# Second attention of a two-block model: heads worked in pairs instead of one by one

## The edit

Two heads are one step, cut into three parts j = 0, 1, 2 (two query tiles and the context). In each part the two heads' scores go out alternately, one on rows 0 to 63 of the array and one on rows 64 to 127, into two PSUM banks; four banks (the three and the one that the modulations use) give two sets, so part j+2 waits for the exponentials of part j. VectorE takes maxima, ScalarE exponentials, by part. The multiplication by the shares moves to GpSimd. The third transposed tile of each head is copied by VectorE, the other two by ScalarE. The first three tiles of `w_o` are begun with seven of their eight inputs ahead of the last pair's output, and finished behind it. One of the two late modulations is read before the attention.

```diff
+        def score_bank(i, j, s):
+            n = 2 * ((3 * i + j) % 2) + s
+            return aux[:, n, :] if n < AUX else modp[:]
+        def prob_slot(i, j, s):
+            return p2[:, (6 * i + 2 * j + s) % 9, :]
...
 GpSimd
+            for i in range(AT_PAIRS):
+                pool.wait_ge(sig("shares2"), 2 * i + 1)
+                for s in range(2):
+                    for n in range(2):
+                        p = prob_slot(i, n, s)
+                        ins = pool.tensor_scalar(p, p, stat2[:, 5, 2 * i + s, n:n + 1], None, ALU.mult)
+                    ins.then_inc(sig("probs2"), 1)
+                pool.wait_ge(sig("shares2"), 2 * i + 2)
+                for s in range(2):
+                    for n in range(2):
+                        p = prob_slot(i, 2, s)[:, n * L:(n + 1) * L]
+                        ins = pool.tensor_scalar(p, p, stat2[:, 5, 2 * i + s, 2 + n:3 + n], None, ALU.mult)
+                ins.then_inc(sig("probs2"), 1)
 ScalarE
+            def exps(i, j):
+                act.wait_ge(sig("maxima2"), 3 * i + j + 1)
...
+                for s in range(2):
+                    h = 2 * i + s
+                    for n, cols in ((j, slice(0, 2 * L)),) if j < 2 else ((2, slice(0, L)), (3, slice(L, 2 * L))):
+                        ins = act.activation(prob_slot(i, j, s)[:, cols], score_bank(i, j, s)[:, cols], ACT.Exp, ...)
+                ins.then_inc(sig("exps2"), 1)
+            for i in range(AT_PAIRS + 1):
+                for j in range(3):
+                    if i < AT_PAIRS:
+                        exps(i, j)
+                    if i > 0 and j < 2:
+                        turned_out(i - 1, j, (0, 1))
 VectorE
-                    for n, (part, cols) in enumerate(((0, slice(0, 2 * L)), (1, slice(0, 2 * L)),
-                                                      (2, slice(0, L)), (2, slice(L, 2 * L)))):
-                        p = p2[:, h % 3, part, cols]
-                        ins = ts(p, p, stat2[:, 5, h, n:n + 1], None, ALU.mult)
-                    ins.then_inc(sig("probs2"), 1)
+            modulations(dve, own, 6, 1)
+            for i in range(AT_PAIRS + 1):
+                if i < AT_PAIRS:
+                    pair_maxima(i, 0)
+                if i > 0:
+                    shares(i - 1, 1)
+                if i < AT_PAIRS:
+                    pair_maxima(i, 1)
+                if i > 1:
+                    output_parts(i - 2)
+                if i < AT_PAIRS:
+                    pair_maxima(i, 2)
+                    shares(i, 0)
+                if i > 0:
+                    for s in range(2):
+                        tile = turned_tile(i - 1, s, 2)
+                        full(dve, "lin", tile)
+                        frees(dve.tensor_copy(turned_slot(i - 1, s, 2), lin[:, tile % RING, :]), "lin", tile)
 TensorE
+            def pair_scores(i, j):
+                if 3 * i + j >= 2:
+                    pe.wait_ge(sig("exps2"), 3 * i + j - 1)
+                if j < 2:
+                    cut = slice((1 - j) * P, (2 - j) * P)
+                    for s in range(2):
+                        q, k = half(q2[:, i], s), half(k2[:, i // 4], s)
+                        mm(score_bank(i, j, s), q[:, j * P:(j + 1) * P], k, start=True, stop=False)
...
+                ins.then_inc(sig("scores2"), 1)
+            def turned(i, s, parts):
+                pe.wait_ge(sig("probs2"), 3 * i + 1 + (2 if parts == (2,) else s))
...
+            for i in range(AT_PAIRS + 1):
+                if i < AT_PAIRS:
+                    pair_scores(i, 0)
+                if i > 0:
+                    turned(i - 1, 0, (0, 1))
+                if i < AT_PAIRS:
+                    pair_scores(i, 1)
+                if i > 1:
+                    pair_output(i - 2)
+                if i > 0:
+                    turned(i - 1, 1, (0, 1))
+                if i < AT_PAIRS:
+                    pair_scores(i, 2)
+                if i > 0:
+                    turned(i - 1, 0, (2,))
+                    turned(i - 1, 1, (2,))
...
-            for n in range(8):
-                taken(pe, "lin", output_tile(n))
-            split_linear("w_o", KT, lambda kt: (hn_hi[:, kt, :], out_lo[:, kt, :]), 2 * L)
+            w_o_part(0, range(KT - 1))
+            pair_output(AT_PAIRS - 1)
+            for n in range(1, 3):
+                w_o_part(n, range(KT - 1))
+            for n in range(3):
+                w_o_part(n, range(KT - 1, KT))
+            for n in range(3, KT):
+                split_unit("w_o", n, KT, lambda kt: (hn_hi[:, kt, :], out_lo[:, kt, :]), 2 * L)
```

More of the change, by code:

```diff
@@ L69 @@
 SLOT = 2 * KT * P
+AT_PAIRS = AT_HEADS // 2
 STEPS = 4
@@ L81 @@
     ("ev_in", 18), ("glu", 8), ("ev_out", 8), ("od_ki", 1), ("od_in", 24), ("od_out", 8),
-    ("qkv", 12), ("attn", 3 * AT_HEADS + 8), ("w_o", 8), ("ffn0a_in", 2 * FH), ("ffn0a_out", 8), ("ffn0b_in", 2 * FH),
+    ("qkv", 12), ("attn", 3 * AT_HEADS + AT_HEADS // 2), ("w_o", 8), ("ffn0a_in", 2 * FH), ("ffn0a_out", 8), ("ffn0b_in", 2 * FH),
     ("ffn0b_out", 8), ("ssm_dt", 1), ("ssm_in", 48),
@@ L91 @@
     ("out1", 8),
-    ("norm2", 2), ("rope", 5), ("v_tok2", 2), ("attention", 3 * AT_HEADS), ("norm3", 2),
[1 row of a table added]
     ("norm4", 2), ("ssm_rows", 1), ("bc_tok", 4), ("bx_tok", 4), ("xc_tok0", 2), ("xc_tok1", 2), ("states0", 2),
@@ L352, in program @@
         mask_b2 = mem.take(P).bitcast(BF16).rearrange("p (a b) -> p a b", a=2)
-        p2 = mem.take(3, 3, 2 * L)
+        p2 = mem.take(9, 2 * L)
         mem.at = 22528 + HN
-        pt2 = mem.take(3, 3, 2 * L)
+        pt2 = mem.take(9, 2 * L)
         mem = Memory(arena, 22528 + HN)
@@ L430, in taken, with turned_slot, turned_tile, output_tile @@
             eng.wait_ge(sems_[tile % n], turns + (tile // n + 1))
[L432 to L440, removed]
+        def score_bank(i, j, s):
[3 more added lines that the diff above has]
+            return p2[:, (6 * i + 2 * j + s) % 9, :]
+        def turned_slot(i, s, n):
+            return pt2[:, (6 * i + (2 * s + n if n < 2 else 4 + s)) % 9, :]
+        def turned_tile(i, s, n):
+            before = 1 if i else 0
+            return lin_of["attn"] + max(7 * i - 1, 0) + (4 + s + before if n == 2 else s * (2 + before) + n)
+        def output_tile(i):
+            return lin_of["attn"] + min(7 * i + 8, 7 * AT_PAIRS - 1)
         def cb_tile(g):
@@ L758, in second_block_scalar @@
                    lambda n: v_tok2[:, 2 * n:2 * n + 2, :].rearrange("p a b -> p (a b)"))
-            for i in range(AT_HEADS + 2):
-                if i < AT_HEADS:
-                    act.wait_ge(sig("maxima2"), i + 1)
-                    for n, (part, cols) in enumerate(((0, slice(0, 2 * L)), (1, slice(0, 2 * L)),
-                                                      (2, slice(0, L)), (2, slice(L, 2 * L)))):
[L765 to L781, removed]
@@ L782, in second_block_scalar @@
-            full(act, "lin", output_tile(7))
+            def exps(i, j):
+                act.wait_ge(sig("maxima2"), 3 * i + j + 1)
+                heads = slice(2 * i, 2 * i + 2)
+                if j > 0:
+                    tiles = slice(0, 2) if j == 1 else slice(2, 4)
+                    act.activation(stat2[:, 3, heads, tiles], stat2[:, 3, heads, tiles], ACT.Exp)
+                for s in range(2):
+                    h = 2 * i + s
+                    for n, cols in ((j, slice(0, 2 * L)),) if j < 2 else ((2, slice(0, L)), (3, slice(L, 2 * L))):
+                        ins = act.activation(prob_slot(i, j, s)[:, cols], score_bank(i, j, s)[:, cols], ACT.Exp,
+                                             scale=AT_SCALE, bias=stat2[:, 1, h, n:n + 1],
+                                             accum_out=stat2[:, 2, h, n:n + 1])
+                ins.then_inc(sig("exps2"), 1)
@@ new lines, in turned_out @@
+            def turned_out(i, s, parts):
+                for n in parts:
+                    tile = turned_tile(i, s, n)
+                    full(act, "lin", tile)
+                    frees(act.activation(turned_slot(i, s, n), lin[:, tile % RING, :], ACT.Copy), "lin", tile)
+            for i in range(AT_PAIRS + 1):
[4 more added lines that the diff above has]
+                        turned_out(i - 1, j, (0, 1))
+                if 5 <= i < 8:
+                    weights_hi(act, "w_o", i - 5)
@@ L783, in second_block_scalar @@
+            full(act, "lin", turned_tile(AT_PAIRS - 1, 1, 2))
             weights_hi(act, "w_o", 3)
@@ new lines, in second_block_vector, with pair_maxima @@
+            modulations(dve, own, 6, 1)
+            def pair_maxima(i, j):
+                heads = slice(2 * i, 2 * i + 2)
+                dve.wait_ge(sig("scores2"), 3 * i + j + 1)
+                for s in range(2):
+                    h, bank = 2 * i + s, score_bank(i, j, s)
+                    if j < 2:
+                        own.mark(dve.tensor_reduce(stat2[:, 0, h, j:j + 1], bank, AX_X, ALU.max))
+                    else:
```

(101 more changed lines are left out.)

## What the kernel has to compute

```python
def softmax_with_sink(logits, sink):
    full = jnp.concatenate([logits, jnp.broadcast_to(sink, logits.shape[:-1] + (1,))], axis=-1)
    return jax.nn.softmax(full, axis=-1)[..., :-1]

def attention_mixer(h, hc, w_qkv, w_o, sinks, cos, sin, with_ctx_out):
    ...
    def block(n):
        ...
        s_ctx = jnp.einsum('bqgrd,bkgd->bgrqk', qb, kc).astype(F32) * scale
        s_win = jnp.einsum('bqgrd,bkgd->bgrqk', qb, kb).astype(F32) * scale
        s_win = jnp.where(valid, s_win, -jnp.inf)
        p = softmax_with_sink(jnp.concatenate([s_ctx, s_win], axis=-1), sink).astype(v.dtype)
        return (jnp.einsum('bgrqk,bkgd->bqgrd', p[..., :C], vc)
                + jnp.einsum('bgrqk,bkgd->bqgrd', p[..., C:], vb))
    ...
    y = o @ w_o
    ...
    sc = jnp.einsum('bqgrd,bkgd->bgrqk', qc, kc).astype(F32) * scale
    pc = softmax_with_sink(sc, sink).astype(vc.dtype)
    oc = jnp.einsum('bgrqk,bkgd->bqgrd', pc, vc).reshape(b, C, Q_DIM)
    return y, oc @ w_o
```

## Baseline

| what | us |
|---|---|
| time before, median of 3 runs (lowest to highest) | 1649.93 (1643.41 to 1653.74) |
| the profiled execution's own time, and its span | 1642.69, 1640.9 |
| busy in the span: TensorE, VectorE, ScalarE, GpSimd | 1536.1, 755.4, 599.6, 207.0 |
| second attention in the trace: first score matmul, last scores done, first `w_o` matmul | 464.5, 574.2, 592.4 |
| one pair of heads in its steady stretch | 13.1 to 13.7 |

### Profiler output for the unedited kernel

One profiled execution on the slowest core, in us unless ns is written; L12 is line 12 of the kernel. 1 busy time (PEld: TensorE's weight loads), 2 busy tenths in 40 slices (PEclk: granted clock), 3 DMA queues, 4 the chain that ended last, 5 costly groups with the idle time before them and its releaser, 6 DMA issues.

```text
span 1640.9 us, 22685 instructions
## 1 busy us (share of the span) xinstructions
PE 1536.1 (94%) x9424; PEld 1282.3 (78%) x9424; DVE 755.4 (46%) x1208; ACT 599.6 (37%) x1126; POOL 207.0 (13%) x195
## 2 busy tenths in 40 slices
PE   7998999899979989999999998799999899999997
PEld 6887789677835566788888886578898689899997
DVE  6762145334157735323322333766664872345453
ACT  4343244325126635222122223442344560343342
POOL 2000285011000001111001112000000130021111
PEclk9799999899969999999999998899999998999998
DMA  7413554775200014223322231222352242645451
GB/s 233 145 53 107 208 182 152 301 283 224 77 1 0 27 52 179 77 87 106 107 98 95 71 111 57 103 103 84 122 180 77 82 177 77 256 172 190 169 178 38
DMA packets 36109, 206.84 MB, mean 126 GB/s; under 512 B 4952, under 2 KB 9480, under 8 KB 14888
## 3 DMA queue, kind: packets, MB, share of 16 engines
q1 hardware_dynamic: 33344, 200.11, 33.6%
q10 hardware_dynamic: 1848, 2.52, 0.8%
q0 software_dynamic: 816, 2.78, 0.5%
HBM read 202.76 MB, written 2.62 MB: 125 GB/s over the span
## 4 chain that ended last, share of the span: by engine, by line
PE 85%; DVE 6%; ACT 4%; DMA 3%; issue 1%; POOL 1%; SPq 1%; ACTq 0%; DVEq 0%; POOLq 0%
PE lin L1679 17%; PE lin L1681 17%; PE lin L1680 17%; PE lin L1646 8%; PE lin L1791 3%; PE aux L2021 2%; PE modp L1717 2%; PE lin L2044 2%; DMA ring<-ada_in 1%; PE lin L2200 1%; PE aux L2027 1%; PE aux L1733 1%; PE lin L1662 1%; PE lin L1663 1%; PE aux L2117 1%
## 5 line engine op out<-in xcount | busy, mean ns | idle before, releaser
L592 DVE TENSOR_TENSOR w_split<-ring,w_split 128x1024 fp32r<-128x1024 f32 (+1 forms) x140 | 186.4, 1336 | 365.3 <-ACT w_split L587 365.0
L587 ACT ACTIVATE w_split<-ring 128x1024 fp32r<-128x1024 f32 (+1 forms) x140 | 158.1, 1133 | 412.2 <-PE lin L1681 379.5
L1679 PE MATMUL lin<-hn_hi,w_split 128*128 128x512 f32 (+1 forms) x792 | 274.4, 346 | 5.3 <-DVE w_split L592 3.5
L1681 PE MATMUL lin<-hn_hi,w_split 128*128 128x512 f32 (+1 forms) x792 | 274.1, 346 | 0.0
L1680 PE MATMUL lin<-hn_lo,w_split 128*128 128x512 f32 (+1 forms) x728 | 249.1, 342 | 0.0
L1679 PEld LDWEIGHTS lin<-hn_hi,w_split 128*128 128x128 f32 x792 | 150.8, 190 | 23.8 <-issue 5.8
L1681 PEld LDWEIGHTS lin<-hn_hi,w_split 128*128 128x128 f32 x792 | 150.8, 190 | 18.0
L1680 PEld LDWEIGHTS lin<-hn_lo,w_split 128*128 128x128 f32 x728 | 138.9, 191 | 15.7
L1679 PE MATMUL lin<-hn_hi,w_split_ssm 128*128 128x512 f32 (+2 forms) x392 | 134.6, 343 | 17.1 <-DVE w_split_ssm L592 11.0
L1680 PE MATMUL lin<-hid_split,w_split 128*128 128x512 f32 (+1 forms) x416 | 143.2, 344 | 0.0
L1680 PE MATMUL lin<-hn_lo,w_split_ssm 128*128 128x512 f32 (+2 forms) x392 | 133.6, 341 | 0.0
(11 more groups left out here) (382 smaller groups left out, 2712.4 us busy)
## 6 DMA issues: line engine op xcount, KB each, us to landing
ring<-ada_in SPq DMA_DIRECT2D x48, 1024.0 KB, 5.0
ring<-ssm_in_in SPq DMA_DIRECT2D x24, 1024.0 KB, 4.8
ring<-od_in_in SPq DMA_DIRECT2D x12, 1024.0 KB, 4.9
ring<-ffn0a_in_in SPq DMA_DIRECT2D x11, 1024.0 KB, 4.9
ring<-ffn0b_in_in SPq DMA_DIRECT2D x11, 1024.0 KB, 4.8
ring<-ffn1a_in_in SPq DMA_DIRECT2D x11, 1024.0 KB, 4.9
ring<-ffn1b_in_in SPq DMA_DIRECT2D x11, 1024.0 KB, 4.8
ring<-ev_in_in SPq DMA_DIRECT2D x9, 1024.0 KB, 13.5
```

The source lines that it names most:

```text
L587: act.activation(parts[:, 0], w, ACT.Copy).then_inc(sig("w_high"), 1)
L592: dve.tensor_tensor(parts[:, 1], w, parts[:, 0].bitcast(F32), ALU.subtract).then_inc(sig("w_low"), 1)
L1679: mm(lin[0:m, tile % RING, 0:width], hi, x_hi, start=kt == 0, stop=False)
L1681: ins = mm(lin[0:m, tile % RING, 0:width], lo, x_hi, start=False, stop=kt == kts - 1)
```

## Expected

TensorE was taken to bound the steady attention, then a loop over the engines of about 11.3 us a pair. Gains of 13 to 15 us over some seven pairs and 9 at the ends made 24 less: 1626 us, 1610 to 1641.

## Measured

About level: a run takes 0.41% less time than it did.

| | before | after |
|---|---|---|
| median of 20 runs, us | 1645.43 | 1639.64 |
| ratio (95% interval) | | 0.9959 (0.9946 to 0.9972) |
| profiled execution: its time, its span, us | 1642.69, 1640.9 | 1638.0, 1636.2 |
| TensorE busy, us | 1536.1 | 1512.4 |
| GpSimd busy, us | 207.0 | 286.7 |

The kernel is 0.4% faster, where 24 us (1.5%) were forecast. TensorE lost 24 us of work, but a pair of heads takes a microsecond longer than before. (Before the change a pair is read from the start of one output to that of the fifth after it, 499.42 to 566.58 us; after the change from one reciprocal to the fifth after it, 498.96 to 571.05. Before the change four of the five pairs took 13.1 to 13.5 us and one 14.4.)

A forecast was written before the change was run, and what follows sets the result against it.

The forecast's parts named there:

- The halves of the array overlap: Scores on the two halves of the array's rows overlap, so a pair's scores fall from 7.0 us to 3.8 to 5.1.
- A loop over TensorE, VectorE and GpSimd sets the pair: In the steady part, TensorE's work falls to 9.5 to 10.7 us and a loop over the engines of about 11.3 us sets the pair.
- the terms named: Loop parts: transposes 0.97 twice, score part 1.65, output 2.74, context scores 1.2, maxima and shares about 2.05, two GpSimd multiplications.
- A GpSimd multiplication at 0.65 us: In the pair's loop, each of two GpSimd multiplications was priced like a GpSimd cast of the same 512 columns, 0.65 us.
- The branch that allowed for a dearer GpSimd: In the pair's loop, GpSimd at 1.3 us a multiplication would give about 1635 us; no chance of its own was given.
- TensorE's clock: put at nothing in the sum: Risk: waits for GpSimd inside each pair halve the clock, 10 us of work takes 20, time near 1675 us; no own chance.
- VectorE has room: In the steady pairs, VectorE's and ScalarE's work of 7 to 8 us a pair fits.
- The ends give 9 us: The tail loses most of 6.6 us of waiting, the projection covers the last output's wait, the start shortens: 9 us together.
- 13 to 15 us were forecast: Gain in the steady part from the shorter loop, over some seven pairs: 13 to 15 us.

## Review

### Why the prediction was wrong in size

The cause of the small gain is the multiplication on GpSimd. It stands in the loop that sets a pair of heads, it takes 1.55 us for 512 columns, and with the wait that it makes TensorE's clock falls to half. A run in which GpSimd only copied the same tiles, so that the shares are left out of the result, took 1607.7 us against 1642.8 before the change on the same chip; the changed kernel itself took 1639.6 against 1645.4, 0.9959 of before. GpSimd's price is its own and not VectorE's doing: the four multiplications from 527.25 to 533.41 us took 1.56 us each for the first two and 1.52 for the last two, and VectorE worked beside the first two and was idle from 530 us on. The two shares of the loss were taken apart: with extra matmuls that held the clock up while GpSimd stayed slow, a pair took 12.47 us, against 14.42 as changed and 10.51 with the copies. So the clock costs 1.95 us a pair and GpSimd's price 1.96.

- **The halves of the array overlap: right.** At the full clock two heads' f32 scores of 512 columns take 1.06 us together, where one head's took 1.05 before; a pair's scores with their masks fall from 7.0 to about 3.7 us (1.28 twice and 1.09), just under the low end of the 3.8 to 5.1 that was forecast. The Trainium skill, in "TensorEngine Tiling (Array Packing)", section "Tiling Modes", says that different tiles of the array can run matmuls in parallel, and the trace agrees with that 1.06 us. With the heads' scores issued one after the other, each with its mask, the same kernel took 1661 us.
- **A loop over TensorE, VectorE and GpSimd sets the pair: right, in its order.** The chain of waits runs through the transposes, the score part, the output, the other transposes, the context scores, maxima, shares and multiplications. Its length was put too high at the price that was assumed: the terms named add up to 10.9 us, the forecast went on with 11.3, and with copies on GpSimd a pair took 10.51, the score part 1.28 of it instead of the 1.65 assumed. With copies at 0.59 us, about the price that the forecast took, the kernel gained 35 us and not 24.
- **A GpSimd multiplication at 0.65 us: wrong, and the main step that failed.** The price was taken from a cast on the same engine with the same 512 columns. A copy is indeed that cheap (1.18 us for two), but a multiplication by one number per partition takes 1.55 us, so the two in the loop take 3.12 us and not 1.3. At that price and at the full clock a pair takes 12.47 us, only 1 us under the 13.43 of before. The branch that allowed for a dearer GpSimd stopped at 1.3 us and gave 1635 us. The Trainium skill, in "GPSIMD Engine Reference", section "Engine selection", sends elementwise work to VectorE and calls GpSimd's one-input operations roughly line-rate: the trace agrees with the first (0.48 us for the same multiplication on VectorE, 1613.5 us in all); the second fits the copy's 0.59 us here and not the 1.55 us of this multiplication.
- **TensorE's clock: put at nothing in the sum, which was the second step that failed.** It was named only as a risk, one that would hold the clock at half through the stage, near 1675 us. What happened lies between: TensorE waited 2.97 to 3.51 us for GpSimd in each of the five steady pairs, the clock stood at 0.50 in the work that followed, and then it came back. The eight transposes took 1.97 us instead of 1.09, the output up to 3.71 instead of 2.74. The sum should have held some of it, since the kernel before showed the same at its end: a wait of 3.72 us and then an output of 4.35 us. A long wait is not the whole rule of these falls: with the heads' scores one after the other a wait of 1.83 us was followed by one, with the copies a wait of 1.0 us was not, and before the change there was one with no wait over 0.40 us ahead of it.
- **VectorE has room: right, and it was the better place.** It worked 8.0 us a pair, as forecast. With the multiplications left on VectorE a pair took 10.56 us and the kernel 1613.5 us, VectorE being then the limit at 9.65 busy in 10 us.
- **The ends give 9 us: about right in size, by luck.** The forecast took it mostly from the tail, where TensorE waited 6.6 us before; about 5 of them stayed, 4.8 in one wait for GpSimd ahead of its last transposes. It was the start that gave most: from the first score to the first output that VectorE splits it took 37.7 us before and 28.2 after. From the start of the last output's split to the last addition of squares for the next normalization it took 47.3 and then 40.7 us; 4.9 us of that were the projection's first matmuls, which now stand ahead of the last output. That makes 9.5 + 6.6 - 4.9 = 11.2 us. All of the measured gain comes from there; the stretch between the first and the last split, for whose pairs 13 to 15 us were forecast, lost 3.2: its five steady pairs lost 4.9 together, what follows them won 1.8. In the profiled executions the changed kernel began this attention 2.4 us later, 2.05 us of that behind code that is the same in both, so that 5.7 us were left at the end of the stretch.
- **The measured time lies inside the range of 1610 to 1641 us, and that is luck too.** The multiplication and the clock cost about 27 us over seven pairs (1.96 and 1.95 us each), where the range left 15 above 1626. About 12 came back from elsewhere: 0.8 us a pair from a loop that was otherwise shorter than summed, 2 from the ends, and 4.5 from the time before, which was 1645.4 us in 20 runs and not the 1649.9 of three.

### What to carry to other kernels

Price an operation from the same operation on the same engine, not from its neighbour: a copy and a multiplication differ by 2.6 times on GpSimd here, and an error of 0.9 us in one operation of a loop over several engines, which stands there twice, goes into every turn of it. Freeing the busiest engine paid here only down to the next loop, and the waits that then appeared on TensorE cost twice, once as waits and once as the lower clock after them. Where such a wait can't be removed, it is worth testing whether extra matmuls on TensorE that fill it make the kernel faster.

### What the runs showed of the hardware that was not expected

- GpSimd: an in-place f32 multiplication by a column of numbers takes 1.55 us for 128x512 and 0.91 for 128x256 (in rows of four); an in-place f32 copy of 128x512 takes 0.59. VectorE does the same 128x512 multiplication in 0.48.
- Three extra matmuls a pair made the kernel faster, 0.9890 of before against 0.9959, by holding the granted clock at 1.00 where it had fallen to 0.50 after each wait.
- Two heads' f32 matmuls on rows 0 to 63 and 64 to 127, into two PSUM banks, overlap: four instructions take 1.06 us where two took 1.05. With the mask's matmul over all rows between the heads' scores, two heads' would take about 2.44 us with their masks at the full clock (estimated from 1.22 for one), against 1.28.
